# Norm weights of the prefix tiles move from GpSimd to VectorE, with the load order, the sum of squares and 18 early products changed beside it

**Trace summary.** The page is one execution under the profiler, slowest core; times in us unless marked ns, Lnnn a source line. Parts: engine busy times, 40 slices in busy tenths (PEclk is TensorE's granted clock), DMA queues, the critical chain, the costliest instruction groups (busy, mean ns, idle before and its releaser), DMA issues.

```text
span 406.9 us, 7080 instructions; the slowest of 8 cores (404.5 to 406.9 us)
## 1 busy us (share of the span) xinstructions
PE 385.6 (95%) x2774; PEld 364.8 (90%) x2774; DVE 191.1 (47%) x439; ACT 125.2 (31%) x240; POOL 62.2 (15%) x61
## 2 busy tenths in 40 slices
PE   1899999999999999999999999999999999999991
PEld 1799998888978889989999988999999999999991
DVE  1744432424824707786656468546545545500002
ACT  2434582074515295384110331211000000210111
POOL 1797000000110008554000000400000000000000
PEclk9989999999999999999999999999999999999997
DMA  7978789100330005634444134799998999859921
GB/s 193 324 258 174 160 235 301 57 2 0 106 101 0 2 1 145 224 108 136 137 144 156 54 89 119 225 290 289 309 285 258 260 265 283 251 166 261 274 87 59
DMA packets 20070, 69.04 MB, mean 170 GB/s; under 512 B 2690, under 2 KB 3238, under 8 KB 20038
## 3 DMA queue, kind: packets, MB, share of 16 engines
q1 hardware_dynamic: 18918, 66.84, 54.5%
q0 software_dynamic: 688, 1.22, 1.9%
q10 hardware_dynamic: 432, 0.54, 0.7%
HBM read 67.16 MB, written 1.43 MB: 169 GB/s over the span
## 4 chain that ended last, share of the span: by engine, by line
PE 88%; DVE 5%; DMA 2%; ACT 2%; POOL 1%; issue 1%; SPq 0%; ACTq 0%; DVEq 0%; POOLq 0%
PE banks L513 37%; PE banks L498 11%; PE banks L540 8%; PE banks L542 8%; PE banks L541 8%; DMA ring<-in_xp 2%; PE banks L618 2%; PE banks L619 2%; PE banks L620 2%; PE banks L605 2%; DVE p_hT_lo L1084 1%; PE banks L698 1%; DVE s_rh L1388 1%; PE banks L632 1%; ACT p_hT_hi L829 1%; PE banks L571 1%
## 5 line engine op out<-in xcount | busy, mean ns | idle before, releaser
L513 PE MATMUL banks<-hw,ring 128*128 128x146 f32 x1168 | 151.4, 290 | 8.7 <-DMA ring<-in_w 8.7
L513 PEld LDWEIGHTS banks<-hw,ring 128*128 128x128 f32 x1168 | 148.6, 191 | 9.0 <-DMA ring<-in_w 8.7
L540 PE MATMUL banks<-p_w_hi,p_hT_hi 128*128 128x512 f32 (+1 forms) x168 | 62.4, 372 | 2.8 <-DVE p_hT_lo L1084 2.8
L541 PE MATMUL banks<-p_w_lo,p_hT_hi 128*128 128x512 f32 (+1 forms) x168 | 60.6, 361 | 0.0
L542 PE MATMUL banks<-p_w_hi,p_hT_lo 128*128 128x512 f32 (+1 forms) x168 | 60.6, 361 | 0.0
L498 PE MATMUL banks<-f_hid,ring 128*128 128x146 f32 x352 | 44.2, 287 | 0.0
L498 PEld LDWEIGHTS banks<-f_hid,ring 128*128 128x128 f32 x352 | 44.0, 189 | 0.0
L540 PEld LDWEIGHTS banks<-p_w_hi,p_hT_hi 128*128 128x128 f32 x168 | 32.2, 192 | 7.6 <-issue 3.4
L542 PEld LDWEIGHTS banks<-p_w_hi,p_hT_lo 128*128 128x128 f32 x168 | 32.3, 192 | 4.6
L541 PEld LDWEIGHTS banks<-p_w_lo,p_hT_hi 128*128 128x128 f32 x168 | 32.3, 192 | 4.2
L1045 ACT ACTIVATE f_ge<-f_c 128x146 f32<-128x146 f32 x22 | 7.2, 326 | 71.7 <-DVE f_c L1442 71.7
(11 more groups left out here) (338 smaller groups left out, 478.3 us busy)
## 6 DMA issues: line engine op xcount, KB each, us to landing
ring<-in_w SPq DMA_DIRECT2D x103, 512.0 KB, 6.3
ring<-in_xn SPq DMA_DIRECT2D x14, 512.0 KB, 5.4
ring<-in_xp SPq DMA_DIRECT2D x7, 512.0 KB, 9.9
m_masks<-in_masks SPq DMA_DIRECT2D x1, 657.0 KB
xw<-in_xw SPq DMA_DIRECT2D x1, 292.0 KB, 4.2
xw<-in_xw ACTq DMA_DIRECT2D x1, 292.0 KB, 8.4
out_y<-f_y SPq DMA_DIRECT2D x1, 292.0 KB, 2.6
m_C_s<-in_sc SPq DMA_DIRECT2D x1, 258.0 KB
```

The lines of the kernel that those rows point to most:

```text
L513: u = pe.matmul(out, ring[:, slot_of(("w", j)), k * P:(k + 1) * P], mov[:, k, :], start=n == 0, stop=n == KD - 1)
L540: pe.matmul(out, x_hi, w_hi, start=k == 0, stop=False)
L541: pe.matmul(out, x_hi, w_lo, start=False, stop=False)
```

**Starting point.**

| | before |
|---|---|
| time, median of 3 runs | 407.96 us (407.31 to 409.44) |
| profiled execution | 408.72 us |
| span of its slowest core (core 1), cores 404.5 to 406.9 | 406.9 us |
| PE busy, share of the span | 385.6 us, 95% |
| DVE, ACT, POOL busy | 191.1, 125.2, 62.2 us |
| mean granted clock of PE, by core | 0.989 to 0.996 |
| share of the chain that ended last: PE, DVE, DMA | 88%, 5%, 2% |
| first product on PE (core 1) | 8.71 us |

**Reference program.**

```python
def _rmsnorm(x, g):
    xf = x.astype(jnp.float32)
    y = xf * lax.rsqrt(jnp.mean(xf * xf, axis=-1, keepdims=True) + EPS) * g.astype(jnp.float32)
    return y.astype(x.dtype)

def _layer(x, ...):
    h = _rmsnorm(x, norm1)
    gq, gk, gv, gr, glr, mq, mk, mv, mo, mi, mf = _split_proj(h @ w_in)
    ...                                   # GLA and mLSTM over all frames, in blocks
    x = x + mix.astype(x.dtype) @ w_out
    y, conv_new = _conv_ffn(_rmsnorm(x, norm2), conv_st, w_g, w_u, conv_w, conv_b, w_d)
    x = x + y
```

**Change tried.** The second half of the core's own input is issued by SP ahead of the weights, on the queue of the first half, no longer by ACT. `xp 2` goes behind `gq0` in the stream. The multiplication of the 7 prefix tiles by the norm weights is a step `gain` on DVE, placed in the order; tiles 0 and 1 are prepared around `gate` and `gq0`, and `pre(0, 1)` comes after `gq0`. POOL now adds the squares of the core's own input from 8 parts down to one (it was 8 to 4), after the first tile's low part is there, and issues its small loads after that; PE then takes one product for the sum of squares and not four. PE begins with 18 products of ones, into a bank that is used later.

```diff
@@ -84,12 +84,13 @@
 N_UNITS = JOB["down0"] + NF
 WEIGHTS = lambda names: [("w", JOB[x]) for x in names]
 
-STREAM = WEIGHTS(("gk0", "gk1")) + [("xp", 0)] + WEIGHTS(("gate",)) + [("xp", 1), ("xp", 2)] + WEIGHTS(("gq0",)) \
-    + [("xp", i) for i in range(3, NP)] + WEIGHTS(("gq1", "mv0", "mv1", "mv2", "mv3")) \
+STREAM = WEIGHTS(("gk0", "gk1")) + [("xp", 0)] + WEIGHTS(("gate",)) + [("xp", 1)] + WEIGHTS(("gq0",)) \
+    + [("xp", i) for i in range(2, NP)] + WEIGHTS(("gq1", "mv0", "mv1", "mv2", "mv3")) \
     + [("xn", i) for i in range(NP)] + [("w", i) for i in range(JOB["mk0"], JOB["mo0"])] \
     + [("xu", i) for i in range(NP)] + [("w", i) for i in range(JOB["mo0"], N_UNITS)]
 PLACE = {x: i for i, x in enumerate(STREAM)}
 OWN_BANKS, PRE_BANKS, MISC_BANKS = (0, 1, 2, 3), (4, 5), (6, 7)
+EARLY_MATMULS = 18
 FIRST_OUT = [f"out{d}" for d in range(4)]
 
 
@@ -100,10 +101,10 @@
     own = lambda x: [("mm", x), ("evac", x)]
     split = lambda x: [("split", x)]
 
-    o = [("warm",), ("window",), ("mm", "gk0")] + split("gk0") + [("mm", "gk1")] + split("gk1") + [("squares1",), ("mm", "gate")] + split("gate")
-    o += [("xp", 0), ("xp", 1)] + pre(0, 0) + [("xp", 2)] + pre(0, 1) + [("mm", "gq0"), ("spread1",), ("xp", 3), ("norm1",)] + pre(0, 2)
-    o += [("xp", 4), ("root1",), ("evac", "gk0")] + pre(0, 3) + [("xp", 5), ("evac", "gk1")] + pre(0, 4) + [("xp", 6)]
-    o += [("evac", "gate")] + pre(0, 5) + [("evac", "gq0")] + pre(0, 6)
+    o = [("warm",), ("window",), ("mm", "gk0")] + split("gk0") + [("mm", "gk1")] + split("gk1") + [("squares1",), ("gain", 0), ("mm", "gate")] + split("gate")
+    o += [("xp", 0), ("gain", 1), ("xp", 1)] + pre(0, 0) + [("mm", "gq0"), ("spread1",), ("gain", 2), ("gain", 3), ("xp", 2), ("xp", 3)]
+    o += pre(0, 1) + [("norm1",), ("gain", 4), ("xp", 4), ("root1",)] + pre(0, 2) + [("gain", 5), ("xp", 5), ("evac", "gk0")] + pre(0, 3)
+    o += [("gain", 6), ("xp", 6), ("evac", "gk1")] + pre(0, 4) + [("evac", "gate")] + pre(0, 5) + [("evac", "gq0")] + pre(0, 6)
     o += [("mm", "gq1")] + split("mv0") + [("evac", "gq1"), ("mm", "mv0")] + split("mv1") + [("evac", "mv0"), ("mm", "mv1")] + split("mv2")
     o += [("evac", "mv1"), ("mm", "mv2")] + split("mv3") + [("evac", "mv2")] + own("mv3") + [("xn", i) for i in range(NP)]
 
@@ -336,6 +337,7 @@
         @block.sync
         def _(sp):
             sp.dma_start(xw[:, 0:HALF, :], a["xw"][:, 0:HALF, :]).then_inc(sem("xw_in0"), 16)
+            sp.dma_start(xw[:, HALF:KD, :], a["xw"][:, HALF:KD, :]).then_inc(sem("xw_in1"), 16)
 
             def wait_free(x):
 
@@ -389,14 +391,10 @@
             pool.memset(wz[:, :], 0.0).then_inc(sem("wz_zeroed"), 1)
             pool.memset(pf["gt"][:, :, :], 0.0).then_inc(sem("gt_set"), 1)
 
-            pool.wait_ge(sem("cols_in"), 16)
-            for i in range(NP):
-                wait_loaded(pool, ("xp", i))
-                x = ring[:, slot_of(("xp", i)), :].rearrange("p (k t) -> p k t", k=KD)
-                pool.tensor_tensor(x, x, cols[:, K_N1:K_N1 + KD].unsqueeze(2).to_broadcast([P, KD, P]), ALU.mult).then_inc(sem("x_gained"), 1)
-                if i == 1:
-                    pool.wait_ge(sem("xw_squared"), 1)
-                    G(pool.tensor_tensor(xsq[:, 0:HALF, :], xsq[:, 0:HALF, :], xsq[:, HALF:KD, :], ALU.add), "squares1")
+            pool.wait_ge(sem("xw_squared"), 1)
+            pool.wait_ge(sem("x_lo"), 1)
+            for n in (4, 2, 1):
+                G(pool.tensor_tensor(xsq[:, 0:n, :], xsq[:, 0:n, :], xsq[:, n:2 * n, :], ALU.add), "squares1")
             pool.wait_ge(sem("wz_zeroed"), 1)
             pool.dma_start(wz[R_LOW:R_LOW + RANK, :], a["wz"]).then_inc(sem("wz_in"), 16)
             pool.dma_start(wz[R_ONE:R_ONE + 1, :], a["bz"]).then_inc(sem("wz_in"), 16)
@@ -552,8 +550,8 @@
 
             def spread1():
                 pe.wait_ge(sem("ones_set"), 3)
-                pe.wait_ge(sem("squares1"), 1)
-                spread_sum(("spread1",), *[xsq[:, n, :] for n in range(HALF)])
+                pe.wait_ge(sem("squares1"), 3)
+                spread_sum(("spread1",), xsq[:, 0, :])
 
             def gates_turned(part):
                 x = ("gates_turned", part)
@@ -775,6 +773,9 @@
                      "turn_gk": turn_gk, "rows_spread": rows_spread, "key_query": key_query, "score": score, "mixed_m": mixed_m,
                      "mixed_g": mixed_g, "head_sum": head_sum, "state_g": state_g, "state_m": state_m, "norm2": norm2,
                      "norm3": norm3, "mm_first": mm_first}
+            pe.wait_ge(sem("ones_set"), 1)
+            for _ in range(EARLY_MATMULS):
+                pe.matmul(ps[:, MISC_BANKS[1], 0:P], ones[:, :], ones[:, :], start=True, stop=True)
             for name, *rest in order:
                 if name in steps:
                     steps[name](*rest)
@@ -798,7 +799,6 @@
         @block.scalar
         def _(act):
             act.dma_start(cols[:, :], a["cols"]).then_inc(sem("cols_in"), 16)
-            act.dma_start(xw[:, HALF:KD, :], a["xw"][:, HALF:KD, :]).then_inc(sem("xw_in1"), 16)
             S = Counted(act, sem, "act_step")
             bank = lambda x: ps[:, misc.bank(x), :]
 
@@ -1077,6 +1077,11 @@
                 parts = list(zip(unit_parts(g, at, x, "w_lo"), unit_parts(g, at, x, "w_hi")))
                 for n, ((lo, src), (hi, _)) in enumerate(parts):
                     V(dve.tensor_tensor(lo, src, hi.bitcast(F32), ALU.subtract), "w_lo" if n == len(parts) - 1 else None)
+
+            def gain(i):
+                wait_loaded(dve, ("xp", i))
+                x = ring[:, slot_of(("xp", i)), :].rearrange("p (k t) -> p k t", k=KD)
+                V(dve.tensor_tensor(x, x, cols[:, K_N1:K_N1 + KD].unsqueeze(2).to_broadcast([P, KD, P]), ALU.mult), "x_gained")
 
             def xp(i):
                 x = ring[:, slot_of(("xp", i)), :].rearrange("p (k t) -> p k t", k=KD)
@@ -1458,7 +1463,7 @@
                     V(dve.tensor_tensor(ff["y"][:, tiles, :], ff["yg"][:, tiles, :],
                                         ff["rstd3"][:, :].unsqueeze(1).to_broadcast([P, tiles.stop - tiles.start, T]), ALU.mult), "y_ready")
 
-            steps = {"window": window, "split": split, "xp": xp, "norm1": norm1, "root1": root1, "prefix_rstd": prefix_rstd, "decay_z": decay_z,
+            steps = {"window": window, "split": split, "gain": gain, "xp": xp, "norm1": norm1, "root1": root1, "prefix_rstd": prefix_rstd, "decay_z": decay_z,
                      "decay_logs": decay_logs, "suffix": suffix, "total": total, "largest": largest, "largest_spread": largest_spread,
                      "prefix_end": prefix_end, "evac": evac, "window_gates": window_gates, "window_rows": window_rows, "decay_w": decay_w,
                      "decay_window": decay_window, "level_keys": level_keys, "kg_low": kg_split, "level_queries": level_queries, "prefix_over": prefix_over, "denominators": denominators, "u_turned": u_turned, "sigmoid": sigmoid, "row_columns": row_columns,
```

**Predicted.** Prefix tile preparation was taken to bound the opening. Waits, clock and sum offered 2.8 + 1.4 + 0.75 = 5.0 us; with the last tiles still lagging, 3.5 us came off, giving 404.4 us, range 402.6 to 406.6.

**Outcome.** The kernel now needs 4.3% more time.

The changed kernel took 424.96 us (median of 4, 424.62 to 426.6) against 408.01 us for the kernel before in the same measurement (407.31 to 409.44): a ratio of 1.0426, interval 1.0399 to 1.0452. That is 17 us slower, where 3.5 us less was forecast.

What follows compares the result with a forecast made beforehand.

Steps and rivals of the forecast that it cites:

- waits: TensorE's waits for low parts of the prefix tiles in the opening: 2.8 us in all to be saved.
- a clock dip to be won back: TensorE's granted clock of 0.57 from 19 to 23 us, a loss of some 1.4 us that would mostly end.
- a shorter sum of squares: Sum of squares with one product in place of four: 0.75 us less of its 1.00.
- fill time in which TensorE waits for weights anyway: Early products at the kernel's start: they would use only TensorE's idle time before its weights arrive; no saving given.
- VectorE staying slow beside GpSimd: Prefix tiles: at 1.7 us a pass, tiles 4 to 6 take 4.7 us each, time 408.2 us; slower had chance 0.03.
- 3.8 us for a tile on VectorE and ScalarE in turn: Prefix tile preparation: 1.24 + 1.07 + 1.24 and some latency, against about 3.1 us of products, so last tiles lag.
- the first products at 17.2 us: Tile 0's products on TensorE would begin near 17.2 us, 1.4 us earlier than 18.63.
- the shift of the end of the first group: The last prefix tiles' products would end near 42.5 us, not 46.1; 3.5 us taken off the time.

**Why the prediction was wrong.**

**The main cause of the measured 4.26%: TensorE's clock, not the order of work.** In all four measured executions two or four of eight cores had a mean granted clock of 0.92, and the others 0.99. In the one that was profiled, those cores were at 0.81 from about 14 to 174 us. On core 6 that made 128 us of what core 0 of the same execution did in 110 us, 571 and 568 instructions of TensorE; the spans were 422.6 and 402.1 us, and the time is that of the slowest core. The earliest core without the loss ended 404.5 - 402.1 = 2.4 us before the earliest core of the kernel before, in one execution of each. In two later measurements, on two chips, the same kernel, unaltered, took 406.22 and 405.63 us, ratios 0.9956 (0.9935 to 0.9977) and 0.9953 (0.9931 to 0.9974). So 17 us slower is what that measurement gave, and not what the instructions of the change cost by themselves.

**What brought the 0.81 on is only partly settled.** The early products (18 products of ones, which the change puts ahead of TensorE's first real ones) probably have a part in it on one chip: there 9 of 12 executions of the changed kernel lost clock with the 18 products taken over zeros, 1 of 8 without them. The denser opening alone does not do it: without the early products the kernel took 405.42 us, ratio 0.9936 (0.9912 to 0.996). Nor do the early products alone: added to the kernel before they gave 4 executions of 10 with lost clock, where that kernel by itself had 6 of 23. On another chip the changed kernel lost clock in 1 of 12 executions with and 1 of 12 without them. So the chip, or the time of the measurement, weighs too; the kernel before lost clock in 6 of 23, 2 of 21 and 0 of 29 executions on three chips. But the chip alone does not decide either. In each of four measurements the changed kernel, early products included, lost clock in a larger share of its executions than the kernel before beside it: 4 of 4 against none of 4 (by their times), 9 of 12 (over zeros) against 6 of 23, 2 of 9 against 2 of 21, 1 of 12 against 0 of 29. With equal odds inside each measurement, and independent executions, that would come up about 1 time in 8,000, nearly all of it owed to the first two. Whether the chip of the first measurement was like that of the 9 in 12 was not tried. Whether it matters on which queue the own input is loaded stayed open too, since on the chips where it was put back the changed kernel itself seldom lost clock.

**The step that failed** is a term that the sum put at nothing: a fall of the granted clock. The sum added up waits, a clock dip to be won back and a shorter sum of squares, left the clock of every core otherwise as it was, and gave a slower result a chance of 0.03. The fall to 0.81 cost the slowest core 20.5 us against a core without it. Of the early products the prediction said only that they "fill time in which TensorE waits for weights anyway". By the waits this is true: the first real product came at 9.18 us with them and at 8.27 without, on two cores whose spans were 403.0 and 402.8. But it priced them only as time on an engine's queue; that they brought the fall on is not shown. I gave no chance to a change of the granted clock for the worse, though the table before the change showed the clock to differ by core, and the trace a dip to 0.57 that I meant to win back. The way to a slower result that I did name, VectorE staying slow beside GpSimd, did not come: on core 0 its passes took 1.24 us but for two beside GpSimd's sums, of 1.72 and 1.36. On another chip, on the two cores that came last to the next block, one pass each took 2.01 and 2.35 us there, and the last tiles' passes 1.24 again.

**The mechanism of the opening was right.** I forecast 3.8 us for a tile on VectorE and ScalarE in turn, the first products at 17.2 us and the end of the first group near 42.5. On core 0 of the measured execution, which lost no clock, the low parts of tiles 4 and 5 began 3.74 us apart (30.02 and 33.76), and the group ended at 42.5. The first products began at 16.75 us on a core of another chip, and at 17.39 on a core of the kernel without early products.

**The size of the gain was wrong too.** Of the 3.5 us forecast, executions in which no core lost clock show 407.3 - 405.6 = 1.7 us on one chip and 407.6 - 405.8 = 1.8 on another. The mis-sized term is the shift of the end of the first group, 46.1 to 42.5 us, which set core 1 of one execution against a core without any delay. Cores differ on both sides, and the last one counts: the next block of products began at 44.4 to 46.7 us on the cores of the kernel before, and at 41.9 to 44.0 us on those of the changed kernel on a chip where it seldom lost clock, so the last core gained 2.7 us and not 3.6. That last core, core 5, waited for a load: its second prefix tile landed 14.07 us after it was issued, and the tile's multiplication then began at 17.98 us and took 2.01 beside GpSimd's sums (start us, us, what, below). Core 0 of the same execution began that multiplication at 16.03 us.

```profile
3.81 14.07 DMA ring<-in_xp
17.98 2.01 DVE ring L1084
...
43.97 9.97 PE banks L511 x80
```

The clock dip was not on every core either. In the profiled execution of the kernel before, cores 0, 1, 4 and 5 fell to 0.50 to 0.52 in the window from 19 to 21 us. Cores 2, 3, 6 and 7 did not dip; the row of core 2 from 19 to 23 us (busy us and instructions by engine, then clock, DMA share, GB/s):

```profile
19.00:23.00 4.00, 4.00 (x33) 4.00 (x32) 1.57 (x1) 1.17 (x4) 3.92 (x3) 1.00 1.03 347
```

Over 29 executions of the kernel before on one chip, the cores with a mean clock of 0.992 or less (the four that dipped had 0.989 or 0.990) had a median span of 405.2 us and the others 403.8, which agrees with the 1.4 us forecast for the dip; in 23 of the 29 the slowest core was one of the first kind. In the changed kernel's undisturbed executions there, 2 of 88 cores were as low, and the others' median was 402.4 us.

The execution that I read was also a long one, 408.72 us with a slowest span of 406.9, where the median of that span over the 29 executions is 405.5; it went to 403.2 us, 2.3 us less. The time beyond that span grew from 1.8 to 2.4 us between these medians, which no row explains.

The Trainium skill, page "TensorE: Matmul & The Clock Gate", Part 1, describes a peak-current limiter that takes a whole die of four cores to 13/16 of the clock. The trace agrees on the level, 0.81; on the extent it differs and decides: cores 2 and 3 were at 0.924 and 0.925, cores 0 and 1 of the same die at 0.995. Two executions look as that page has it, with a mean of 0.815 or 0.816 over the whole span on all four cores of a die: one of the changed kernel without early products (470.12 us), and one of the kernel before with them (472.36 us). The same page of the Trainium skill advises to reckon with that clock for sustained dense products on all cores; here most executions kept 0.99, and in these the changed kernel took 405.6 to 405.8 us.

**What to carry to other kernels.**

Products put in ahead only to raise TensorE's clock are not worth their place just because TensorE was idle: look first whether the work behind them waits for something else (here the tiles' preparation, 405.4 us without the 18 products and 405.6 with them), and leave them out if so. On all eight cores, look at the clock and span of each core before reading any other row, and run before and after on more than one chip: the same program was 4% slower in one measurement and 0.5% faster in two. Take the base of a sum from the typical slowest core, not from one execution's.

**What the runs showed of the hardware that was not expected.**

- At 0.81 the pace fell less than the clock: 571 instructions in 128 us against 568 in 110 us, a pace of 0.86. Products of 512 columns back to back started every 0.263 us on core 6 and every 0.227 on core 0, which is 0.86 too.
- Early products of zeros were followed by the loss in 9 of 12 executions, so it doesn't need other operands than zeros in those products.
- The granted clock in the rows reads 1.00 at the start of the kernel although the first products ran at little more than half the pace: 11 instructions in 2 us at 1.00 against 18 in 2 us, also at 1.00, once early products had gone ahead. A slow start is seen in the counts, not in the clock's column.
